# One norm's squares moved ahead of a weight split, two feed-forward units interleaved, and layer 1's context slices placed between evictions

### Which function is being tuned?

```
h = modulate(rmsnorm(x, norm1_g[l]), shift1, scale1)
P = h @ w_in[l]                      # -> [q | k | v | hyena u | gate_a | gate_b]
x = x + gate1 * (merge(attention(q, k, v), hyena(u), ga, gb) @ w_o[l])
h = modulate(rmsnorm(x, norm2_g[l]), shift2, scale2)
x = x + gate2 * ((silu(h @ w1) * (h @ w3)) @ w2)     # layer 0: dense; layer 1: top 2 of 8 experts
```

### What does the change do?

Three edits, none of which adds or removes arithmetic.

- **Squares.** A new semaphore `wo_added` is incremented when the first chunk (j = 0) of a `wo` unit has been added into X; `evac` still follows the second. In layer 0 ACT's square of the first chunk waits for `wo_added` and that of the second for `evac`. After the last `wo` unit both squares stand ahead of the high part of the second `up` unit; after the others they stand behind the high part, as before.
- **Two streamed units.** PE multiplies the first two `up` units interleaved by chunk, the second three chunks behind (`UP_LAG`). The waits of the second unit stand at k = 3.
- **Context slices.** Only the eight latent items of norm 2 stand before the loop of the hyena inputs. The context items stand behind the evictions of n = 0 (two), 1 (two), 2 (one), 3 (two) and 4 (one), on ACT and on DVE.

```
+UP_LAG = 3
+CONTEXT_ITEMS = {0: (8, 10), 1: (10, 12), 2: (12, 13), 3: (13, 15), 4: (15, 16)}
...
-                norm_hi(2 * l, SHIFT1, HH, 2 * (8 - early), DK if l else 2 * DK)
+                norm_hi(2 * l, SHIFT1, HH, 2 * (8 - early), DK - 2 * (8 - early) if l else 2 * DK)
...
-                    if l and n == 1:
-                        norm_hi(2, SHIFT1, HH, 2 * DK - 2, 2)
+                    if l and n in CONTEXT_ITEMS:
+                        norm_hi(2, SHIFT1, HH, CONTEXT_ITEMS[n][0], CONTEXT_ITEMS[n][1] - CONTEXT_ITEMS[n][0])
...
                 for n in range(WO_U):
-                    if l == 0 or n < 2:
+                    if n < WO_U - 1 and (l == 0 or n < 2):
                         hi(b["wo"] + n + 2, n % 2, b["wo"] // 2 + (n + 2) // 2)
                     if l == 0:
+                        act.wait_ge(wo_added, n + 1)
+                        norm_square(2 * l + 1, 2 * n)
                         act.wait_ge(evac, evb[l]["wo"] + n + 1)
-                        for k in range(2 * n, 2 * n + 2):
-                            norm_square(2 * l + 1, k)
+                        norm_square(2 * l + 1, 2 * n + 1)
+                        if n == WO_U - 1:
+                            hi(b["wo"] + n + 2, n % 2, b["wo"] // 2 + (n + 2) // 2)
...
-                norm_lo(2 * l, SHIFT1, na1, HH, HL, end=2 * DK - 2 if l else None)
+                norm_lo(2 * l, SHIFT1, na1, HH, HL, end=DK if l else None)
...
-                    if l and n == 1:
-                        norm_lo(2, SHIFT1, na1, HH, HL, 2 * DK - 2, 2 * DK)
+                    if l and n in CONTEXT_ITEMS:
+                        norm_lo(2, SHIFT1, na1, HH, HL, *CONTEXT_ITEMS[n])
...
-                    last.then_inc(evac, 1)
+                        last.then_inc(evac if j else wo_added, 1)
...
-                    streamed(1, 0).then_inc(unit_done, 1)
...
-                    up_second(0)
+                    for k in range(DK):
+                        pe.wait_ge(n_lo, items_before[1] + 2 * (k + 1))
+                        up_streamed(0, k)
+                        if k == UP_LAG:
+                            ready(b["up"] + 1)
+                            pe.wait_ge(up_mid, 1)
+                        if k >= UP_LAG:
+                            up_streamed(1, k - UP_LAG)
+                    for k in range(DK - UP_LAG, DK):
+                        up_streamed(1, k)
```

### What does the profiler show before the change?

One profiled execution on the slowest core, in us unless ns is written; L12 is line 12 of the kernel. 1 busy time (PEld: TensorE's weight loads), 2 busy tenths in 40 slices (PEclk: granted clock), 3 DMA queues, 4 the chain that ended last, 5 costly groups with the idle time before them and its releaser, 6 DMA issues.

```text
span 1776.6 us, 38526 instructions
## 1 busy us (share of the span) xinstructions
PE 1690.8 (95%) x17640; PEld 1279.5 (72%) x17640; DVE 697.5 (39%) x989; ACT 420.3 (24%) x583; POOL 48.0 (3%) x60
## 2 busy tenths in 40 slices
PE   7999999999899999999999898999999998999986
PEld 3777766788688888886877788775666765776743
DVE  5447656444633333997764563211001010101012
ACT  4233244333422223223533543000000000000001
POOL 0000000002000000220000000000000000000000
PEclk9999999999999999999999998999999999999999
DMA  9731212125223333685322249989999999999995
GB/s 389 300 110 55 100 48 72 60 95 211 105 96 126 127 122 121 247 298 196 119 95 96 99 156 414 343 361 413 427 428 428 428 428 427 428 427 427 428 426 227
DMA packets 46753, 439.79 MB, mean 248 GB/s; under 512 B 5361, under 2 KB 5617, under 8 KB 12418
## 3 DMA queue, kind: packets, MB, share of 16 engines
q1 hardware_dynamic: 40034, 399.47, 56.2%
q0 software_dynamic: 5552, 34.90, 5.3%
q10 hardware_dynamic: 1008, 3.02, 0.4%
HBM read 433.83 MB, written 3.54 MB: 246 GB/s over the span
## 4 chain that ended last, share of the span: by engine, by line
PE 80%; DMA 8%; DVE 7%; ACT 2%; issue 2%; DVEq 0%; SPq 0%; ACTq 0%
PE psum L2250 19%; PE psum L1753 14%; PE psum L1755 13%; PE psum L1754 13%; PE psum L2269 9%; DMA expert_units<-in_moe_up 4%; DMA expert_units<-in_moe_w 2%; PE psum L2227 2%; DMA expert_units<-in_moe_up_rest 1%; ACT units_hi L711 1%; DVE units_lo L1087 1%; PE psum L1992 1%; PE psum L2014 1%; PE psum L1798 1%; DVE squares L1181 1%
## 5 line engine op out<-in xcount | busy, mean ns | idle before, releaser
L2250 PE MATMUL psum<-expert_units,gathered 128*32 128x256 f32 (+1 forms) x8064 | 408.3, 362 | 13.0 <-DMA expert_units<-in_moe_up_rest 6.2
L2250 PEld LDWEIGHTS psum<-expert_units,gathered 128*32 128x32 f32 x8064 | 289.2, 110 | 128.3 <-issue 12.4
L1753 PE MATMUL psum<-h_hi,units_hi 128*128 128x512 f32 (+1 forms) x928 | 344.9, 372 | 13.1 <-DVE h_lo L1169 6.2
L1755 PE MATMUL psum<-h_hi,units_lo 128*128 128x512 f32 (+1 forms) x928 | 336.2, 362 | 0.0
L1754 PE MATMUL psum<-h_lo,units_hi 128*128 128x512 f32 (+1 forms) x928 | 336.1, 362 | 0.0
L1087 DVE TENSOR_TENSOR units_lo<-raw_units,units_hi 128x2048 fp32r<-128x2048 f32 (+2 forms) x88 | 175.2, 1991 | 264.1 <-ACT units_hi L711 264.1
L711 ACT ACTIVATE units_hi<-raw_units 128x2048 fp32r<-128x2048 f32 (+2 forms) x88 | 147.2, 1673 | 415.6 <-PE psum L1755 360.9
L1753 PEld LDWEIGHTS psum<-h_hi,units_hi 128*128 128x128 f32 x928 | 176.6, 190 | 54.7 <-issue 23.0
L2269 PE MATMUL psum<-expert_units,expert_midT 128*32 128x256 f32 x3600 | 201.3, 380 | 12.2 <-DMA expert_units<-in_moe_w 10.0
L1755 PEld LDWEIGHTS psum<-h_hi,units_lo 128*128 128x128 f32 x928 | 176.4, 190 | 27.1
L1754 PEld LDWEIGHTS psum<-h_lo,units_hi 128*128 128x128 f32 x928 | 176.8, 190 | 24.2
(11 more groups left out here) (326 smaller groups left out, 1689.9 us busy)
## 6 DMA issues: line engine op xcount, KB each, us to landing
expert_units<-in_moe_up SPq DMA_DIRECT2D x64, 2048.0 KB, 30.3
expert_units<-in_moe_w SPq DMA_DIRECT2D x40, 2048.0 KB, 31.4
expert_units<-in_moe_up_rest SPq DMA_DIRECT2D x32, 1536.0 KB, 29.8
raw_units<-in_w_in SPq DMA_DIRECT2D x40, 1024.0 KB, 4.8
raw_units<-in_ffn_w SPq DMA_DIRECT2D x22, 1024.0 KB, 4.9
mod_units<-in_w_mod_rows POOLq DMA_DIRECT2D x20, 1024.0 KB, 6.0
raw_units<-in_ffn_w SPq DMA_DIRECT2D x16, 704.0 KB, 5.6
raw_units<-in_w_pab SPq DMA_DIRECT2D x16, 512.0 KB, 3.6
```

The lines of the kernel that those rows point to most:

```text
L1753: MM(o, wh, xh, start=first, stop=False)
L1755: return MM(o, wl, xh, start=False, stop=last)
L2250: ins = MM(o[GRP * q:GRP * (q + 1), :], G[:, k, at, GRP * rr:GRP * (rr + 1)], W[:, kk, q, :], start=k == 0 and rr % 2 == 0, stop=k == DK - ...
```

### How long did it take before?

| what | value |
|---|---|
| median of three runs | 1778.02 us |
| the profiled execution | 1778.41 us |
| span of its instructions | 1776.6 us |
| PE busy | 1690.8 us, 95% of the span |
| DVE busy | 697.5 us, 39% |
| ACT busy | 420.3 us, 24% |
| mean of the granted TensorE clock | 0.987 |
| share of the chain that ended last | PE 80%, DMA 8%, DVE 7%, ACT 2% |

### What was expected?

PE was taken to bound the kernel, busy between the two places, with nothing later making up a delay. Terms 1.1 + 4.1 + 1.7 + 1.6 = +8.5 us gave 1786.5 us, range 1782.0 to 1790.5.

### Faster or slower?

The edit cost 0.57% of the run time.

| what | before | after |
|---|---|---|
| median on the same chip | 1777.85 us (1775.06 to 1779.5) | 1787.3 us (1785.67 to 1790.21) |
| ratio to before, 95% interval | | 1.0057 (1.0037 to 1.0076) |
| the profiled execution, its span | 1778.41, 1776.6 us | 1785.67, 1783.8 us |
| PE busy | 1690.8 us | 1692.4 us |
| mean of the granted TensorE clock | 0.987 | 0.986 |

The change makes the kernel 0.57% slower, 9.5 us by the medians, 7.2 by the spans of the profiled executions. The forecast was 1786.5.

What follows compares the result with a forecast made beforehand.

Steps and rivals of the forecast that it cites:

- Squares: After layer 0's last `wo` unit, DVE's late low part delays the reciprocal and PE: +1.1 us.
- Credit: First two `up` units: at chunk 3 PE waits for `up_mid`, behind all 16 norm items on DVE: +4.1 us.
- Clock after the wait: PE's 5.4 us wait at chunk 3 lowers the granted TensorE clock: +1.7 us, bounds 0 and 3.6.
- Context slices: Layer 1's hyena inputs: items in the loop make PE reach the product on DVE later: +1.6 us.
- The ring: Each hyena loop pass chains ACT and DVE: 7.3 us with two items, 6.9 with one; PE needs 5.75.
- 891.2 - 889.65: Context slices' price: PE reaches the product on DVE at 891.2, where it began at 889.65: +1.6 us.
- rival 3: The clock falls once more, in the wait ahead of the hyena transposes: 1788.3 us; chance 0.14.
- The price of a fall, 1.8: One clock fall at a hyena unit costs 1.8 us: that unit took 7.6, the next 5.75.

Runs made afterwards that it cites:

- e1: Kernel before with the squares edit alone; 1774.41 us, ratio 0.9999 to before.
- e4: The changed kernel without PE's wait for the credit (`up_mid`) at chunk 3; 1780.21 us, ratio 1.0025 to before.
- e8: The changed kernel with 20 matmuls of no use in each of PE's two waits of about 5 us; 1785.38 us, ratio 1.0051 to before.
- e6: Kernel before with ten items ahead of the hyena loop, six in pairs at n = 1, 2, 3, scaled while ACT waits for PE; 1773.44 us, ratio 0.9980.
- e9: e7 with the second `up` unit two chunks behind the first instead of one; 1771.45 us, ratio 0.9983 to before.
- e2: Kernel before with the two streamed units alone, including the wait for the credit; 1781.97 us, ratio 1.0029 to before.
- e3: Kernel before with the context slices alone; 1781.39 us, ratio 1.0030 to before.
- e5: Kernel before with the two `up` units streamed, the second one chunk behind, without the wait for the credit; 1774.33 us, ratio 0.9984 to before.
- e7: Kernel before with the edits of e5 and e6 together; 1772.27 us, ratio 0.9978 to before.
- e11: e10 with early squares and the second `up` unit's high and low parts split in halves on ACT and DVE; 1770.56 us, ratio 0.9978 to before.
- e10: e9 with matmuls of no use ahead of chunk 0, the first hyena unit and layer 1's first-convolution products; 1770.6 us, ratio 0.9978 to before.
- e12: Kernel before with only the matmuls of no use of e10; 1776.32 us, ratio 1.0011 to before.

### Why was the prediction right, and where it was not?

Forecast 1786.5, measured 1787.3; the profiled execution was put at a span of 1785.1 and has 1783.8.

**Squares: right.** +1.1 predicted, +1.05 in e1. The high part starts at 448.84 (448.87 predicted), the low part at 450.77 (450.82), the reciprocal at 452.98 (453.03).

**Credit: right.** Removing the wait alone (e4) takes 7.0 us out of the up units. The wait begins behind the 24th matmul and ends at 471.10 (471.5 predicted). Squares and credit together were put at 5.2, and with the clock held up (e8) they are 4.7.

**Clock after the wait: right in kind, and short by a little.** 1.7 predicted, 2.3 by e8. The time at half clock was 6.8 us, twice the 3.4 of the fall in the earlier trace rows. The wait of 5.19 ahead of chunk 0 brought a fall too, which as predicted cost nothing, since PE stood at chunk 3 anyway. By the page of the Trainium skill named in the prediction (TensorE: Matmul & The Clock Gate, section Why this matters for your kernels) a gap above about 3 us costs clock; the waits of 5.19 and 4.80 agree, behind 3.16 us the clock stayed up in before, e6 and e9 and fell in e2, e3, e5 and e7, and the 2.55 us ahead of the first hyena unit, below the page's gap, brought a fall in seven of the experiments. So in these runs 3 us is no sharp bound, on either side.

**Context slices: the mechanism right, the term mis-sized.** +1.6 was predicted and +5.1 measured. The ring's times are right: 7.3 and 6.9 a pass, waits of 0.55, 1.3, 1.3, 0.9 and 3.0 against 0.2, 1.5, 1.4, 1.1 and 2.8, and from ACT's first high part to its last 35.65 us against 35.75. The step that failed is the price "891.2 - 889.65". The 889.65 holds a clock fall at unit 2, and I took it that the fall would go with the wait that it follows. It came at unit 0 instead, behind a wait of 2.55 that stands in both kernels; ACT's first high part started 7.60 behind PE's first matmul, not 5.82. With the code of before such a fall is absorbed, because PE then waits 1.47 at unit 2 and not 2.97, and reaches that unit at the same distance from the first matmul, 14.73 (e1 and e5: 45.0 in all). In the ring nothing absorbs it. A second one followed the wait of 3.0 ahead of the transposes, which is what rival 3 names; e3 has the same wait and no fall there.

The price of a fall, 1.8, was too high. It compared 7.6 us from the start of a unit behind a wait with 5.75 from one high part to the next, and 0.3 of the difference is the start behind the wait: without a fall that distance is 6.11 in e8. The runs give about 1.5 for each: 46.52 against 45.03 (before, e1) at unit 2, 51.60 against 50.18 (after, e8) at unit 0, 51.60 against 50.12 (after, e3) ahead of the product. Without falls the ring then takes some 48.7, an estimate from e3 and e8, where 48.1 was predicted. So of the 3.5 us that are missing, 2.9 are the two falls and 0.6 the ring itself, 0.3 of them at its start. That 48.1 + 1.8 + 1.8 comes to 51.7 as well is chance: the price is too high by as much as the ring is too short.

**Why the total was right all the same.** The two places lost 7.1 + 5.1 = 12.2 us where 8.5 were predicted. Of that, 3.2 us were given back where only the trace of before has a fall, at 811, and 1.8 behind the product, where both have falls at different places; that leaves the 7.2 between the spans. The fall at 896 alone does not explain the 1.8: e1 and e4 have one there too (at 895 and 901), and from the product to the end they take 885.3 and 885.2 us, as the changed kernel does. That cancellation was not foreseen, and that the total came so close is in part luck. It lies in one profiled execution on either side, while the medians differ by 9.5, with an interval of 6.6 to 13.5 that holds 8.5 and 12.2 alike. e1, whose local cost is 1.05 and whose total is unchanged, shows that such an exchange happens. What decides which falls an execution has is not settled: with the same instructions and the same wait of 2.55 ahead of unit 0, the clock fell at unit 2 in before and e2, and at unit 0 in e1 and e5. No run tested what ahead of it makes the difference.

### What carries over to other kernels?

Before a wait is moved to an earlier place on one engine, find where the increment that it waits for stands in the other engine's program: a credit that cost nothing behind the last item held PE for 5 us from the middle of it. Work put between two engines' handshakes lengthens a ring, however idle both engines look; with the scaling where ACT was waiting for PE, and two items fewer in the loop (e6), three of five passes went at PE's pace. So write down what each engine waits for in a pass and put the work there. And an instruction moved out of the way on one engine takes its consumer along on the next: the split in halves (e11) kept the consumer under cover.

### What did the runs show of the hardware that was not expected?

- Equal waits gave unequal clocks: 2.55 us ahead of the first hyena unit brought a fall in e1, e3, e4, e5, e6, e7 and e9 and in the changed kernel, and none in before, e2 and e8, whose wait is the same to 0.01 us.
- At the two places a fall takes 3.4 us at half clock, or 6.8. One of 3.4 cost about 1.5 us where nothing absorbed it, as in e9 (44.38) against e10 (42.92), and the one of 6.8 behind the wait of 4.80 cost 2.3. One of 6.8 at 811 cost 3.2: that stretch takes 360.31 in before and e2, and 357.15 in the changed kernel and e1, which have none.
- Shorter waits bring falls too. Behind the first product PE waits 2.04 to 2.19 us; the clock fell there in before, e1, e2, e3, e4, e5 and e8, and not in the changed kernel, e6, e7 and e9.
- Filling a wait with matmuls of no use took the fall away at that place (e8, e10), but in before it moved the time by +0.11% (e12).
